# Delta steps: the next step's scores and first inverse placed in front of the second direction's state update

## The diff under test

On VectorE, in slot 9 of a period, the state update of the second half's direction moves behind the next step's scores and first inverse. The waits and all other engines stay as they are.

```diff
                         if k == 8 and 0 <= z < NCH - 1:
                             out_add(z)
-                        if k == 9 and 0 <= z < NCH - 1:
-                            advance(z, 1)
                         if k == 9 and s + 1 < NCH:
                             scores_of(s + 1)
                             first_inverse(s + 1)
+                        if k == 9 and 0 <= z < NCH - 1:
+                            advance(z, 1)
                         if s == 0 and k == 3:
```

## The computation

```python
def gated_delta_rule_chunked(q, k, v, g, beta):
    ...
    decay = jnp.exp(jnp.where(incl, g[..., :, None] - g[..., None, :], -jnp.inf))
    k_beta = k * beta[..., None]
    m = jnp.where(strict, jnp.einsum('bhncd,bhnsd->bhncs', k_beta, k) * decay, 0.0)
    t_inv = lax.linalg.triangular_solve(eye + m, ...)
    ...
    a_intra = jnp.where(incl, jnp.einsum('bhncd,bhnsd->bhncs', q, k) * decay, 0.0)

    def step(state, inp):
        q_i, k_i, u_i, w_i, g_i, a_i = inp
        v_new = u_i - jnp.einsum('bhcd,bhde->bhce', w_i, state)
        o = (jnp.einsum('bhcd,bhde->bhce', q_i * jnp.exp(g_i)[..., None], state)
             + jnp.einsum('bhcs,bhse->bhce', a_i, v_new))
        ...
        state = state * jnp.exp(g_last)[..., None, None] + jnp.einsum('bhcd,bhce->bhde', k_dec, v_new)
        return state, o
    ...

def gated_deltanet_bidir(...):
    ...
    fwd = gated_delta_rule_chunked(q, k, v, g[:, :, 0], beta[:, :, 0])
    bwd = flip(gated_delta_rule_chunked(flip(q), flip(k), flip(v), flip(g[:, :, 1]), flip(beta[:, :, 1])))
    return fwd + bwd
```

## Where the time went without the edit

| | |
|---|---|
| time, median of 3 | 2008.03 us (2002.91 to 2008.05) |
| profiled execution, its own time | 2007.89 us |
| span | 2006.1 us |
| TensorE matmul busy | 1937.5 us (97%) |
| VectorE busy | 1333.5 us (66%) |
| ScalarE busy | 819.2 us (41%) |
| GpSimd busy | 390.0 us (19%) |
| TensorE, VectorE busy from 500 to 524 us | 22.14 us, 15.91 us of 24 |

### One profiled run, no edit

One profiled execution on the slowest core, in us unless ns is written; L12 is line 12 of the kernel. 1 busy time (PEld: TensorE's weight loads), 2 busy tenths in 40 slices (PEclk: granted clock), 3 DMA queues, 4 the chain that ended last, 5 costly groups with the idle time before them and its releaser, 6 DMA issues. The chain is left out here.

```text
span 2006.1 us, 38383 instructions
## 1 busy us (share of the span) xinstructions
PE 1937.5 (97%) x15923; PEld 1513.4 (75%) x15923; DVE 1333.5 (66%) x2184; ACT 819.2 (41%) x1536; POOL 390.0 (19%) x378
## 2 busy tenths in 40 slices
PE   7999999998988899999999999999999999999998
PEld 5888887466766687787676666787888888888887
DVE  5675323777766678564543566459988888877886
ACT  5122321544455345222222676445444444444342
POOL 3000001433444455011120361541000000000000
PEclk9999999999999899999999999999999999999999
DMA  6212333000000856821121310433322222269553
GB/s 220 59 43 71 100 89 133 24 4 3 4 4 3 296 180 240 307 85 49 59 74 63 143 48 3 168 91 128 115 82 77 90 73 90 85 226 350 194 194 137
DMA packets 192305, 220.97 MB, mean 110 GB/s; under 512 B 14240, under 2 KB 142212, under 8 KB 191492
## 3 DMA queue, kind: packets, MB, share of 16 engines
q1 hardware_dynamic: 182558, 190.59, 28.7%
q0 software_dynamic: 4640, 17.30, 2.2%
q10 hardware_dynamic: 4934, 10.61, 1.4%
HBM read 176.54 MB, written 41.94 MB: 109 GB/s over the span
## 5 line engine op out<-in xcount | busy, mean ns | idle before, releaser
L229 ACT ACTIVATE w_hi<-w_stage 128x1024 fp32r<-128x1024 f32 x88 | 93.1, 1058 | 307.0 <-PE acc L265 125.2
L263 PE MATMUL mix_acc<-mix_hi,w_hi 128*128 128x512 f32 x416 | 170.1, 409 | 0.0
L237 DVE TENSOR_TENSOR w_lo<-w_stage,w_hi 128x1024 fp32r<-128x1024 f32 x88 | 111.7, 1269 | 82.6 <-ACT w_hi L229 82.5
L265 PE MATMUL mix_acc<-mix_hi,w_lo 128*128 128x512 f32 x416 | 162.9, 391 | 0.0
L264 PE MATMUL mix_acc<-m_lo,w_hi 128*128 128x512 f32 x416 | 162.2, 390 | 0.0
L263 PE MATMUL acc<-h_hi,w_hi 128*128 128x512 f32 x400 | 158.9, 397 | 0.0
L265 PE MATMUL acc<-h_hi,w_lo 128*128 128x512 f32 x400 | 157.6, 394 | 0.0
L264 PE MATMUL acc<-h_lo,w_hi 128*128 128x512 f32 x400 | 156.3, 391 | 0.0
L809 DVE TENSOR_TENSOR raw<-acc,y_tok 128x1024 f32<-128x1024 f32 (+1 forms) x27 | 33.0, 1224 | 135.2 <-PE acc L265 129.6
L1868 PE MATMUL mix_acc<-mix_hi,w_hi 128*128 128x512 f32 x288 | 116.2, 403 | 5.8 <-DVE w_lo L237 3.2
L1869 PE MATMUL mix_acc<-m_lo,w_hi 128*128 128x512 f32 x288 | 113.1, 393 | 0.0
(11 more groups left out here) (532 smaller groups left out, 4972.2 us busy)
## 6 DMA issues: line engine op xcount, KB each, us to landing
w_stage<-in_w_in SPq DMA_DIRECT2D x48, 512.0 KB, 4.5
w_stage<-in_w_up SPq DMA_DIRECT2D x44, 512.0 KB, 4.7
w_stage<-in_w_out SPq DMA_DIRECT2D x32, 512.0 KB, 4.0
w_ada<-in_w_ada SPq DMA_DIRECT2D x32, 512.0 KB, 5.3
w_stage<-in_w_down SPq DMA_DIRECT2D x14, 1024.0 KB, 5.2
a_stage<-hidden_spill SPq DMA_DIRECT2D x12, 1024.0 KB, 6.6
hidden_spill<-hidden SPq DMA_DIRECT2D x22, 512.0 KB, 2.6
spill<-y_tok POOLq DMA_DIRECT2D x20, 512.0 KB, 5.1
```

The source lines that it names most:

```text
L229: nc.scalar.activation(w_hi[:, slot], w_stage[:, slot], ACT.Copy).then_inc(w_hi_ready, 1)
L237: nc.vector.tensor_tensor(lo, w_stage[:, slot, 0:lo.shape[1]], hi.bitcast(F32), ALU.subtract).then_inc(w_lo_ready, 1)
L263: nc.tensor.matmul(acc[:, h, :], w_hi[:, slot, k, :], hi[:, k, tok], start=k == 0, stop=False)
L265: mm = nc.tensor.matmul(acc[:, h, :], w_lo[:, slot, k, :], hi[:, k, tok], start=False, stop=k == kts - 1)
```

## On the chip

Run time went up by 3.2%.

The kernel after the change takes 2069.44 us (median of 4 runs, 2068.42 to 2073.05), the one before 2008.04 us. The ratio is 1.0316, with a 95% interval of 1.0298 to 1.0334: 61.4 us slower.

The account below looks back on a forecast made before the run. The prediction took TensorE, busy 22.14 of 24 us in the delta stage, to have little slack. 13 x 3.1 = 40 us of delay, less 3 us returned, on the kernel before gave 2045 us, range 2033 to 2053.

Parts of the forecast that it names:

- The gain that isn't there: Scores and first inverse at period boundaries: updates are hidden in the gram, so moving them brings the inverse nothing, still turned at 515.25.
- The wait and its size at full clock: TensorE's state sums wait for the moved update, so corner sums begin 3.1 us later at 13 boundaries, 40 us.
- VectorE's lead: Delta stage: VectorE, ahead with its work, no longer keeps TensorE waiting, giving back perhaps 0.2 us a period, 3 us.
- The clock: TensorE's idle stretches could lower the granted clock a little; no separate size, allowed for in the upper end, 2053 us.

## Looking back

### Why the prediction was wrong

**The main cause.** Placed behind the first inverse, the second half's state update ends 3.3 us after the gram matmuls (the products that the scores are made from) instead of together with them. TensorE, which issues the sums that need this state ahead of the new step's first inverse sums (its corner sums), stands still for 3.0 us at each of 13 period boundaries (42.4 us of waits for the state in the stage, 3.5 us before). With TensorE kept busy through these waits by matmuls that nobody reads, the kernel took 2046.25 us beside 2009.29: 37 us (30 to 44) are the later order at full clock. Without them it took 2069.44 us: the other 24 us or so are TensorE's clock, which falls to 1.2 GHz in the state sums behind 12 of the 13 waits (16 of them take 1.98 us instead of 1.09).

**The gain that isn't there: right.** It was forecast that the scores can't start earlier, because the update ran in the time of the gram. After the change VectorE waits for the gram 14 times, 17.9 us in all, and the scores start 1.15 us after the gram's start, 1.14 before. With the late updates left out and that wait still in place the kernel took 2009.55 us beside 2008.41, a ratio of 1.0001, so the wait for the gram costs nothing that can be seen.

**The wait and its size at full clock: right.** It was forecast that each of 13 boundaries grows by 3.1 us, 40 us, of which VectorE's lead gives 3 us back, so 37 us. With the clock held the boundary was 2.9 us longer than before the change (6.35 us against 3.45, from gram to corner sums), and the kernel 37.0 us slower. That the figures agree so closely is in part luck: the 13 boundaries grew by 37.3 us and not 40, and almost none of the 3 us came back (37.3 against 37.0); the two misses cancel.

**The clock: the step that failed, by its size.** The forecast had the idle stretches lower the clock "a little", within the 8 us up to the upper end of 2053 us. Measured at one boundary, the granted clock is 0.50 over both groups of state sums after the wait, which take 1.98 and 1.92 us instead of 1.09 and 1.04; over the stage it is 0.88 instead of 1.00. The stage's matmuls are busy 27.2 us longer in the trace, and the runs with and without the idle time filled differ by 23 to 24 us, 1.8 us a boundary. The kernel before could have priced it. TensorE waited for the state in two places there, 1.55 and 1.96 us, and the state sums behind took 1.47 + 1.92 and 1.98 + 1.59 us instead of 1.09 + 1.04, at a granted clock of 0.59 in the first of them. That is 1.3 and 1.4 us a wait; 13 times this is an estimate of 16 to 19 us, and with it the forecast is 2061 to 2064 us. Measured it was about 24 us; the low clock can last on past the state sums, in the changed kernel for over 12 us behind one of the waits.

The Trainium skill, "TensorE: Matmul & The Clock Gate", section "HAM oscillation — how this bites in real kernels", describes a loop in which a wait before every tile lets the clock fall each time, so that the cost is paid at every tile and not once. This trace agrees: the waits are of about 3 us, state sums at the lower clock follow 12 of 13, and the granted clock is 0.50 behind the one read; here the wait is for VectorE and not for a DMA.

**What the forecast left out.** The late update also holds up VectorE's own next pieces. With the wait for the state taken away (the sums read that direction's state one step old) and the update left behind the inverse, the kernel was still 18.6 us slower. TensorE then waits 10.8 us in all for the copy of the attention window (6.1 before the change) and 7.4 us for the corner mask (1.9 before), and the clock is 0.92 over the stage. In the changed kernel this doesn't come on top: with the clock held, the boundaries' 37.3 us are all of its 37.0 us, and TensorE's wait for the window copy is 4.5 us in the changed kernel. So the parts can't be added. With the update between scores and first inverse the wait is 1.5 us instead of 3.0, and the kernel took 2032.08 us, 22.8 us slower; at full clock its boundary is 1.4 us longer, 13 times 18 us, and the stage's matmuls are busy 7.6 us longer. How the 18.6 us divide into VectorE's delay and the clock was not separated by a run; the trace has the stage's matmuls busy 10.7 us longer.

### What to carry to other kernels

Work on VectorE that ran beside a matmul group it doesn't need was hidden here; put behind the result of that group it cost its delay on the engine that waits for it in order, 3 us, 13 times. When a reordering makes a busy TensorE wait, price the wait twice: the idle time itself, and the matmuls behind it at half the clock. For the second price, look in the trace of the kernel before at what the matmuls behind its own waits take, even if there are only two. An experiment that fills the wait with matmuls that nobody reads tells the two apart in one run.

### What the runs showed that was not expected

- The length of the wait alone doesn't decide whether the clock falls. With the update between scores and inverse, the state sums behind a wait of 1.45 us took 1.98 us at 2 of 13 boundaries and 1.09 us at 11. In the changed kernel waits of 1.55 and 1.96 us near the end of the stage, and the last of the 3 us waits, were followed by state sums of 1.09 us. What decides it stays open.
- With no wait for the state at all, but other waits of up to 1.3 us, the granted clock was 0.92 over the stage.
- Twelve matmuls of 128 x 512 (2.76 us) in a wait of 3 us made the changed kernel 23 us faster (2046.25 us with them, 2069.44 without) though nothing reads what they compute.
- With the same order on VectorE and the late updates left out, VectorE waits 17.9 us for the gram, and the time is still that of the kernel before, 2009.55 us beside 2008.41, a ratio of 1.0001.
